# Attention for pairs of heads: the values in two column halves of TensorE, the denominators in four column quarters

**Trace summary.** How to read it: one execution, slowest core, us unless ns; L and a number is a source line. 1 busy time by engine, 2 the same in 40 slices (tenths; PEclk the granted TensorE clock), 3 DMA queues, 4 the chain that set the end, 5 groups by cost and what they waited for, 6 DMA issues and landing times.

```text
span 1206.5 us, 17351 instructions; the slowest of 8 cores (1203.7 to 1206.5 us)
## 1 busy us (share of the span) xinstructions
PE 1109.0 (92%) x5205; PEld 480.0 (40%) x5308; DVE 583.8 (48%) x726; ACT 541.6 (45%) x709; POOL 169.4 (14%) x320
## 2 busy tenths in 40 slices
PE   1497899889999999999989999999999989999995
PEld 0243344333443333444434444444444434444442
DVE  4617764698556765444543443112734443443114
ACT  1546375899999999222631111113222721111111
POOL 1116410000110000211111111111111111111100
PEclk9998999999999999999989999999999989999998
DMA  9886130001433236845535555455993545545514
GB/s 170 159 178 132 26 61 9 10 18 27 70 52 65 36 69 159 126 76 79 70 44 89 78 72 76 69 76 95 204 214 56 70 70 80 79 72 75 75 26 139
DMA packets 68165, 100.98 MB, mean 84 GB/s; under 512 B 20848, under 2 KB 26480, under 8 KB 68080
## 3 DMA queue, kind: packets, MB, share of 16 engines
q0 software_dynamic: 39872, 68.99, 38.1%
q1 hardware_dynamic: 28208, 30.88, 9.7%
HBM read 153.21 MB, written 8.39 MB: 134 GB/s over the span
## 4 chain that ended last, share of the span: by engine, by line
PE 83%; ACT 6%; DMA 4%; issue 3%; DVE 3%; SPq 0%; DVEq 0%; ACTq 0%; POOL 0%; POOLq 0%
PE psb L963 24%; PE psb L763 20%; PE psb L975 12%; PE psb L891 9%; PE psb L909 7%; PE psb L826 5%; DMA KV<-w_ada_c 3%; PE psb L870 3%; ACT U L1067 2%; PE psb L920 1%; ACT xha L1067 1%; PE psb L796 1%; DMA U<-x_t 1%; DVE U L1343 1%; ACT U L1084 1%
## 5 line engine op out<-in xcount | busy, mean ns | idle before, releaser
L1067 ACT ACTIVATE U<-psb 128x1024 bf16<-128x1024 f32 x171 | 169.7, 1021 | 9.7 <-PE psb L891 9.3
L891 PE MATMUL psb<-U,KV 128*128 128x512 bf16 x500 | 149.0, 377 | 11.9 <-ACT U L1067 6.1
L963 PE MATMUL psb<-U,KV 128*128 128x512 bf16 x659 | 149.6, 383 | 6.0 <-ACT U L1084 5.2
L1004 ACT ACTIVATE tt<-psb 128x512 f32<-128x512 f32 x93 | 55.5, 597 | 213.4 <-PE psb L963 117.1
L1309 DVE RECIPROCAL tt<-psb 64x512 f32<-64x512 f32 x32 | 107.4, 3355 | 72.6 <-PE psb L909 72.4
L963 PE MATMUL psb<-U,wr 128*128 128x512 bf16 x503 | 115.7, 385 | 5.8 <-ACT U L1084 5.2
L1330 DVE SCALAR_TENSOR_TENSOR U<-psb,small,U 128x512 f32<-128x512 f32 x64 | 48.0, 750 | 150.4 <-PE psb L975 123.9
L963 PEld LDWEIGHTS psb<-U,KV 128*128 128x128 bf16 x672 | 66.1, 98 | 87.7 <-issue 10.4
L909 PE MATMUL psb<-U,KV 128*128 128x512 bf16 x333 | 99.6, 378 | 0.9 <-ACT U L1067 0.4
L1067 ACT ACTIVATE xha<-psb 128x1024 bf16<-128x1024 f32 x85 | 86.8, 1021 | 3.8 <-PE psb L891 3.5
L1093 ACT ACTIVATE U<-U 128x512 bf16<-128x512 f32 x32 | 20.1, 629 | 135.1 <-DVE U L1330 135.1
(11 more groups left out here) (173 smaller groups left out, 1412.1 us busy)
## 6 DMA issues: line engine op xcount, KB each, us to landing
KV<-w_gu_c POOLq DMA_DIRECT2D x42, 256.0 KB, 4.9
U<-x_t SPq DMA_DIRECT2D x32, 256.0 KB, 6.7
wr<-w_ada_c POOLq DMA_DIRECT2D x32, 256.0 KB, 6.1
U<-x_t SPq DMA_DIRECT2D x16, 512.0 KB, 13.9
wr<-w_gu_c POOLq DMA_DIRECT2D x32, 256.0 KB, 4.6
out<-U SPq DMA_DIRECT2D x32, 256.0 KB, 4.5
KV<-w_ada_c POOLq DMA_DIRECT2D x4, 1024.0 KB, 30.9
KV<-w_gate_c POOLq DMA_DIRECT2D x16, 256.0 KB, 5.6
```

Source lines behind the costliest of these rows:

```text
L891: m = e.matmul(bank(2 * (N % 2) + i), kT[:, hd, kt * 128:(kt + 1) * 128], qT[:, hd, :], start=True, stop=True)
L963: m = e.matmul(bank(b), w[:, k, :], m2T[:, k, hcol(g)], start=(k == 0), stop=(k == 7))
L1004: e.activation(out=tiles[i], in_=bank(T.bank[label][0]), func=AF.Tanh, scale=0.5).then_inc(s[sem], 1)
L1067: e.activation(out=pT[N % NPT], in_=PSB[N % 2][:, :], func=AF.Exp, scale=ATTN_SCALE).then_inc(s["exp"], 1)
```

**Old kernel.**

| what | value |
|---|---|
| time, median of 3 runs | 1207.76 us (1207.62 to 1208.07) |
| the profiled execution | 1208.06 us, span of the slowest core 1206.5 us |
| granted TensorE clock, mean | 0.985 to 0.986 on all cores |
| busy: TensorE, VectorE, ScalarE | 1109.0, 583.8, 541.6 us |
| first and last `exp` start | 212.6 and 480.6 us |
| `exp` of 128 x 1024, 256 of them | 1021 ns each |
| `tanh` of `zt`, 8 of them, and one table load, on ScalarE | 8.4 and 1.3 us in all |
| `mods` matmuls in the attention, 256 of one column | 7.5 us in all |
| reciprocal of 64 x 512 on VectorE, 32 of them | 3355 ns each |

**Reference program.**

```python
SEQ = 2048; D_MODEL = 1024; N_HEADS = 8; QK_NOPE = 64; QK_ROPE = 32; V_HEAD = 64

proj = h @ w_in                                    # h = adaLN(rms_norm(x)), (S, 1024)
q_a, kv_a, k_rope, conv_in, gate_logits = split(proj)
q  = (rms_norm(q_a) @ w_q_up).reshape(S, 8, 96)    # 64 nope + 32 rotary
kv = (rms_norm(kv_a) @ w_kv_up).reshape(S, 8, 128) # 64 keys + 64 values
s  = q_nope @ k_nope.T + rope(q_rope) @ rope(k_rope).T     # per head, 2048 x 2048
p  = softmax(s / sqrt(96), axis=-1)
y_a = (p @ v) @ w_attn_o                           # attention branch
z   = silu(layer_norm(depthwise_conv(glu(conv_in))))
y_b = z @ w_conv_out                               # convolution branch
x = x + gate_m * ((sigmoid(g_a) * y_a + sigmoid(g_b) * y_b) @ w_out)
x = x + gate_f * ((silu(h2 @ w_gate) * (h2 @ w_up)) @ w_down)   # h2 = adaLN(rms_norm(x))
out = rms_norm(x)
```

**Modification.** Steps now alternate between the two heads of a pair. Scores and `exp` are as before, but the product with the values is issued after every second step, for both heads: for each block of 128 keys two matmuls of 64 columns, one in each column half, then four matmuls of 32 columns of ones, one for each block and head, in the four column quarters of a further bank (6). After the 8 double steps of a pair VectorE copies one half of that bank, adds the other, takes one reciprocal of 64 x 512 and makes four multiplications of 32 x 512. There are four tiles for the results of `exp` in place of three, fillers go to bank 7 alone, and the places of the fillers change.

```diff
-NPT = 3
-FILL = (6, 7)
-LAST = (6, 7, 0, 1, 2, 3, 4, 5)
+NPT = 4
+FILL = (7,)
+LAST = (7, 0, 1, 2, 3, 6, 4, 5)
...
     for hd in range(2, NH):
-        at.setdefault(8 * hd - 12, []).append(("qh", 0, hd))
+        at.setdefault((0, 4, 24, 40)[hd // 2] + 4 * (hd % 2), []).append(("qh", 0, hd))
     for g in range(1, NG):
         for hd in range(NH):
-            at.setdefault(64 * g - 64 + 8 * hd + 10, []).append(("qh", g, hd))
-    for i, n in enumerate((84, 100, 116, 132, 148, 168, 200, 232)):
+            at.setdefault(64 * g - 64 + 16 * (hd // 2) + 12 + 2 * (hd % 2), []).append(("qh", g, hd))
+    for i, n in enumerate((84, 100, 116, 132, 148, 164, 196, 228)):
         at.setdefault(n, []).append(("mods", i + 1))
     for j in range(8):
-        for kind, n in (("zn", 3), ("zt", 8), ("zy", 10)):
-            at.setdefault(n + (13 * j if j < 6 else 187 + 15 * (j - 6)), []).append((kind, j))
+        for kind, n in (("zn", 8), ("zt", 13), ("zy", 23)):
+            at.setdefault(n + 16 * j, []).append((kind, j))
     for n in range(64 * NG):
         if n + 2 < 64 * NG:
             t.order.append(("S", (n + 2) // 64, (n + 2) % 64))
         for label in at.get(n, []):
             atom(label, FILL)
-        t.order.append(("PV", n // 64, n % 64))
+        if n % 2:
+            t.order.append(("PV", n // 64, n % 64))
...
+    pT.append(sqa[:, 1024:2048])
...
-                hd, kp = n // 8, n % 8
+                hd, kp = 2 * (n // 16) + n % 2, n % 16 // 2
...
-            def v_and_ones(kt, hd):
-                at = VA + (kt * 4 + hd // 2) * 192 + 64 * (hd % 2)
-                return KV[:, at:at + 128]
+            def values(hd, kt):
+
+                at = VA + (kt * 4 + hd // 2) * 192 + 128 * (hd % 2)
+                return KV[:, at:at + 64]
...
                 if kp == 0:
-                    if 8 * g + hd >= 2:
-                        e.wait_ge(s["ao"], 8 * g + hd - 1)
+                    if H >= 2:
+                        e.wait_ge(s["ao"], 4 * (H - 1))
                     else:
-                        need(T.free(T.before[4 + hd]))
+                        need(T.free(T.before[4 + H]))
+                    if H:
+                        e.wait_ge(s["qs"], H)
+                    else:
+                        need(T.free(T.before[6]))
                 e.wait_ge(s["exp"], N + 1)
+                probs = [pT[(N - 1) % NPT], pT[N % NPT]]
                 for i in range(2):
                     kt = 2 * kp + i
-                    m = e.matmul(bank(4 + hd % 2), v_and_ones(kt, hd), pT[N % NPT][:, i * 512:(i + 1) * 512], start=(kt == 0), stop=(kt == 15))
+                    for odd in range(2):
+                        e.matmul(bank(4 + H % 2, 64 * odd, 64 * odd + 64), values(2 * hp + odd, kt), probs[odd][:, i * 512:(i + 1) * 512],
+                                 start=(kt == 0), stop=(kt == 15), tile_position=(0, 64 * odd))
+                for i in range(2):
+                    for odd in range(2):
+                        r = 64 * i + 32 * odd
+                        m = e.matmul(bank(6, r, r + 32), KV[:, VA + 64:VA + 96], probs[odd][:, i * 512:(i + 1) * 512],
+                                     start=(kp == 0), stop=(kp == 7), tile_position=(0, r))
                 m.then_inc(s["pv"], 1)
...
-                    e.reciprocal(out=rec[o, :], in_=b[dn, lo:lo + 512]).then_inc(s["rc"], 1)
+                    e.tensor_copy(out=rec[0:64, :], in_=bank(6, 64, 128)).then_inc(s["qc"], 1)
+                    e.wait_ge(s["qc"], H + 1)
+                    e.tensor_tensor(out=rec[0:64, :], in0=bank(6, 0, 64), in1=rec[0:64, :], op=ALU.add).then_inc(s["qs"], 1)
+                    e.wait_ge(s["qs"], H + 1)
+                    e.reciprocal(out=rec[0:64, :], in_=rec[0:64, :]).then_inc(s["rc"], 1)
                     e.wait_ge(s["rc"], H + 1)
-                    e.tensor_tensor(out=aoT[o, g, hd // 2, :], in0=b[o, lo:lo + 512], in1=rec[o, :], op=ALU.mult).then_inc(s["ao"], 1)
+                    for r in range(4):
+                        e.tensor_tensor(out=aoT[32 * r:32 * r + 32, g, hp, :], in0=bank(4 + H % 2, 32 * r, 32 * r + 32),
+                                        in1=rec[32 * (r // 2):32 * (r // 2) + 32, :], op=ALU.mult).then_inc(s["ao"], 1)
```

More of the change, by code:

```diff
@@ L112, in late_weight @@
         else:
-            freed = ("pv", 64 * NG)
+            freed = ("pv", 32 * NG)
         self.slot[label] = (n % NP, self.up("wm%d" % (n % NP), 16), freed)
@@ L372, in late_tile @@
         if n < NTP:
-            freed = ("zsl", 8) if n < 2 else ("ao", NH * NG) if n == 2 else t.free(("qh", NG - 1, NH - 1))
+            freed = ("zsl", 8) if n < 2 else ("ao", 16 * NG) if n == 2 else t.free(("qh", NG - 1, NH - 1))
             t.tile[("p", label)] = (n, freed)
@@ L428, in last_stage @@
             late(("d", b, c))
-    t.before = {b: t.latest[b] for b in range(6)}
+    t.before = {b: t.latest[b] for b in range(7)}
     t.order.append(("S", 0, 0))
@@ L601, in build_nc @@
                 "dg", "cst", "cvr", "zsub", "zmul", "zm", "zt", "zsl", "zsd", "m2", "hv",
-                "S", "exp", "pv", "rc", "ao", "tg", "mt", "wdm", "fx"])
+                "S", "exp", "pv", "rc", "qc", "qs", "ao", "tg", "mt", "wdm", "fx"])
     with contextlib.ExitStack() as stack:
@@ L744, in begin @@
                 b, n, _ = T.bank[label]
-                if label[0] in LATE and b < 6:
+                if label[0] in LATE and b < 7:
                     e.wait_ge(s["exp"], 64 * NG)
-                    if b > 3:
-                        e.wait_ge(s["ao"], 8 * NG - 5 + b)
+                    if b == 6:
+                        e.wait_ge(s["qs"], 4 * NG)
+                    elif b > 3:
+                        e.wait_ge(s["ao"], 4 * (4 * NG - 5 + b))
                 if n > 1:
@@ L892, in S_pair @@
                 m.then_inc(s["S"], 1)
-            def v_and_ones(kt, hd):
-                at = VA + (kt * 4 + hd // 2) * 192 + 64 * (hd % 2)
-                return KV[:, at:at + 128]
+            def values(hd, kt):
+                at = VA + (kt * 4 + hd // 2) * 192 + 128 * (hd % 2)
+                return KV[:, at:at + 64]
             def PV_pair(g, n):
                 N = 64 * g + n
-                hd, kp = n // 8, n % 8
+                H, hp, kp = N // 16, n // 16, n % 16 // 2
                 if kp == 0:
-                    if 8 * g + hd >= 2:
-                        e.wait_ge(s["ao"], 8 * g + hd - 1)
-                    else:
-                        need(T.free(T.before[4 + hd]))
+                    if H >= 2:
+                        e.wait_ge(s["ao"], 4 * (H - 1))
+                    else:
+                        need(T.free(T.before[4 + H]))
[3 more added lines that the diff above has]
+                        need(T.free(T.before[6]))
                 e.wait_ge(s["exp"], N + 1)
+                probs = [pT[(N - 1) % NPT], pT[N % NPT]]
                 for i in range(2):
                     kt = 2 * kp + i
-                    m = e.matmul(bank(4 + hd % 2), v_and_ones(kt, hd), pT[N % NPT][:, i * 512:(i + 1) * 512], start=(kt == 0), stop=(kt == 15))
+                    for odd in range(2):
[6 more added lines that the diff above has]
+                                     start=(kp == 0), stop=(kp == 7), tile_position=(0, r))
                 m.then_inc(s["pv"], 1)
@@ L940, in _ @@
                     if label[2] == 0:
-                        e.wait_ge(s["ao"], 8 * g + 8)
+                        e.wait_ge(s["ao"], 16 * g + 16)
                     lin(label, weight(("wab", g // 2, label[2])), [aoT[:, g, i, :] for i in range(4)])
@@ L1065, in _ @@
                     if N >= NPT:
-                        e.wait_ge(s["pv"], N - NPT + 1)
+                        e.wait_ge(s["pv"], (N - NPT) // 2 + 1)
                     e.activation(out=pT[N % NPT], in_=PSB[N % 2][:, :], func=AF.Exp, scale=ATTN_SCALE).then_inc(s["exp"], 1)
@@ L1299, in _ @@
                     q_rope(label)
[L1300 to L1303, removed]
+                elif kind == "PV" and label[2] % 16 == 15:
+                    hp = label[2] // 16
+                    H = 4 * g + hp
                     e.wait_ge(s["pv"], 8 * H + 8)
                     if H:
-                        e.wait_ge(s["ao"], H)
-                    b = PSB[2]
-                    lo = 512 * (hd % 2)
-                    e.reciprocal(out=rec[o, :], in_=b[dn, lo:lo + 512]).then_inc(s["rc"], 1)
+                        e.wait_ge(s["ao"], 4 * H)
+                    e.tensor_copy(out=rec[0:64, :], in_=bank(6, 64, 128)).then_inc(s["qc"], 1)
[3 more added lines that the diff above has]
+                    e.reciprocal(out=rec[0:64, :], in_=rec[0:64, :]).then_inc(s["rc"], 1)
                     e.wait_ge(s["rc"], H + 1)
-                    e.tensor_tensor(out=aoT[o, g, hd // 2, :], in0=b[o, lo:lo + 512], in1=rec[o, :], op=ALU.mult).then_inc(s["ao"], 1)
+                    for r in range(4):
```

(2 more changed lines are left out.)

**Forecast.** The round trip through a score tile bounds attention: rounds 270 us, tanh work 11 and fillers some 8 give about 289, 19 us more than before. Forecast 1225 us, range 1200 to 1248; slower by over 0.2%: 0.74.

**After the run.** Slower: a run takes 2.0% more time than it did.

The changed kernel takes 1233.03 us (median of five runs) against 1207.76 us before in the same session: a ratio of 1.0204 (95% interval 1.0190 to 1.0217), slower by 25 us. In some executions the cores of one die, or of both, run at a lower clock and take longer; they are left out of the ratios and of the medians under Experiments, where the changed kernel therefore stands at 1232.8 us and the kernel with the split lump has two times and no median.

What follows compares the result with a forecast made beforehand.

Steps and rivals of the forecast that it cites:

- The round trip as the bound: Attention: reusing a score tile takes 0.15 + 0.75 + 1.02 = 1.92 us for two steps, 0.96 each, 246 us for 256.
- The price of a change of width: TensorE in attention: each tile-width change costs 0.10 us, three in two steps 0.3 us, 38 us in all.
- Halves and quarters at the same time: TensorE's products: halves and quarters run together, eight matmuls take the time of seven, saving about 28 us; otherwise about 1330.
- The round after the change: Attention: from the exp before a lump to the exp four steps later takes 4.22 us, 1.06 a step.
- VectorE off the path: Attention: VectorE's shorter work is off the path; no time was put on it.
- Fillers: Attention, other work between steps: some 13 us before the change, some 8 us after.
- The prediction's 289 us for the stretch: Attention after the change: 270 us of rounds, tanh work 11 and fillers some 8, about 289 us.
- Its 19 us more: Attention: about 289 us after the change against 270 before, so 19 us more.
- the chance of a faster kernel: Whole kernel faster by over 0.2%: chance 0.2; if width changes hide behind running matmuls, about 1203 us.

Runs made afterwards that it cites:

- the kernel with the split lump: Changed kernel with values issued after the odd scores, denominators after the next scores, and five result tiles of exp: 1227.34 and 1228.21 us.

**Why the prediction was right, and what it left out.**

**The main cause.** The changed kernel is slower by 25 us because TensorE changes its tile width three times in every two attention steps, at 0.09 to 0.12 us each. These changes stand in a lump of products between two scores, on the round trip scores, exp, scores. With the same lumps and the same stream in one width (two full-width matmuls for the values and one for the denominators, which leaves out a part of the results) the kernel took 1211.1 us in place of 1232.8: 21.7 us less.

**The round trip as the bound: right.** The prediction said that the attention is paced by the way from an exp's end over new scores to the next exp, 0.96 us a step, and not by any engine's busy time. Issuing the products of two steps together, in the old kernel and at full width, added no work and cost 11 us (1219.2 us). The round, from an exp's start to the start of the exp four steps later, was 4.12 us where the sum had given 4.13. The limit of this is TensorE itself: with two changes of width in each step of the old kernel its own work took 1.08 us a step, more than the round trip's 0.96, and set the pace.

**The price of a change of width: right.** It was read from a short stretch of the front stage, 0.31 to 0.32 us between starts instead of 0.22. In the changed kernel the three changes of a lump cost about 0.09, 0.12 and 0.11 us. With each product of the old kernel moved to a column half (which leaves out half of its results), and nothing else changed in the order, the time was 1241.2 us and the step 1.08 us, 0.86 for four matmuls and twice 0.11. The Trainium skill, "TensorEngine Tiling (Array Packing)", section "Key Properties", says that changing the tiling mode drains TensorE; the trace agrees in that every change of width delays the next matmul, by 0.09 to 0.12 us, from halves to quarters as well. Whether the engine drains, or the next weight load is merely not hidden, no run here shows.

**Halves and quarters at the same time: right.** The four quarter-width matmuls start within 0.01 us and last 0.40 us together, one matmul alone 0.38. By the Trainium skill, "TensorE: Matmul & The Clock Gate", section "Measured speedup vs the span model", tiles packed side by side take as long as one matmul and about 4 ns for each further tile; the trace agrees with that.

**The round after the change: right.** The sum was 4.22 us for four steps; the trace has 4.24: 0.14 from an exp's end to scores, 1.40 from these over the lump to the next scores, 0.76 to the exp, 0.92 to the next exp's start and 1.02 for that exp. (The 0.92 between two exps back to back stood in none of the rows ahead of the prediction, which show 0.93.) Against 3.82 before, 64 rounds cost 27 us.

**VectorE off the path: wrong.** The prediction held that VectorE's shorter work doesn't matter. Its busy time doesn't, but a new wait was made: one bank holds the denominators of every pair of heads, and the next pair's first lump waits until VectorE has copied and added, 0.69 + 0.68 us after a start delay. With the bank freed after one copy, so with a shorter hand-over from VectorE to TensorE, the kernel took 1224.8 us, 8.0 less, and the exps' stretch was 7.3 us shorter. The prediction had nothing for this.

**Fillers: mis-sized.** The fillers, pieces of other work between the steps, were put at 8 us after the change, against 13 before. The exps' stretch with the shorter hand-over is 284.3 us; less 64 rounds of 4.246 us and 11 us of tanh and table work, 2 us are left. That the gaps in the round take the fillers in is the likely reason, but not shown.

**How near the sum came, and by what luck.** The prediction's 289 us for the stretch were measured as 291.6: 2 us more for the rounds, 6 less for the fillers, 7 more for the hand-over. The last two nearly cancel, so that the sum came out near owes something to luck. (Its 19 us more were counted from a window of 270 us; from the exps' stretch of 268.0 before it is 21, against 23.6 measured.) The time forecast, 1225 us, lay below that sum, as the chance of a faster kernel was weighed in; the change was forecast at 17 us and measured at 25.

**Why there was no gain to be had.** The change takes an eighth of TensorE's stream away, one matmul of 0.22 us in two steps. But the pairing needs the lump. At full width the lump alone lengthens the round from 3.82 to 4.12 us, and the shorter stream in one width brings it back only to 3.91. With one width and the shorter hand-over, so without the changes of width and without the wait for the addition, the time is 1206.0 us, a ratio of 0.9992 (0.9980 to 1.0003) to the kernel before: no gain clear of the noise. TensorE then waits for exps for 33 us: most of the saving turned into waiting. What is gained is in the fillers, which add some 5 us beside the rounds where they added 13. That comparison leaves a part of the results out and so gives a bound on the idea, not a kernel.

What stays open: the 1.4 us outside the attention; what a change of width consists of; and the places and the single bank of the fillers, which also changed and were not tried by themselves. In the changed kernel TensorE waits 2.3 us in all for VectorE to empty that bank (two waits); the kernel before has no such wait.

**What to carry to other kernels.**

Where two engines hand two buffers back and forth, work out the round trip (end to start, start to start of each leg) before counting work: work put between two legs lengthens the trip, even when the engine has time on average. Count changes of tile width as work, 0.1 us each, and group matmuls so that there are few. Set them against what packing saves: here eight narrow matmuls took the time of three full ones in place of four, 0.22 us saved in two steps, and three changes cost 0.32. When several results are gathered in one bank, look at how long its reader holds it before the next use, and free it with the first instruction that can take all of it.

**What the runs showed of the hardware.**

- A change from column halves to column quarters costs as much as one from full width to halves: 0.55 us from values to denominators where two pairs of matmuls take 0.43.
- In one width a weight load starts 0.2 us ahead of its matmul; at a change of width it starts with it. A load lasts 0.09 to 0.11 us, a change costs 0.09 to 0.12.
- The number of changes alone doesn't set the time. With values and denominators issued apart, so with a fourth change of width for every two steps, the most frequent round fell from 4.25 to 3.92 us and the time from 1232.8 to 1227.3 and 1228.2. Up to 4 us of this come from a shorter wait for the denominators' bank.
- In three experiments the mean granted clock fell below 1.00 in parts of the attention, though TensorE was not idle: 0.89 from 230 to 245 us with values and denominators issued apart (busy 13.3 of 15 us), in one width (12.8) and in one width with the shorter hand-over (12.2). In the changed kernel it was 1.00 there at 12.9 of 15. In the kernel before, one core of eight shows 0.89 there too (13.1), the slowest one 1.00. Of the two levels, 1.2 and 2.4 GHz, the lower one was thus granted for a part of these stretches. What made the difference these runs don't show.
